# Four x buffers, value stores split over two stages, key rows zeroed on GpSimd, grouped queries turned in pieces of 256 columns

**Profile.** The page is one execution under the profiler, slowest core; times in us unless marked ns, Lnnn a source line. Parts: engine busy times, 40 slices in busy tenths (PEclk is TensorE's granted clock), DMA queues, the critical chain, the costliest instruction groups (busy, mean ns, idle before and its releaser), DMA issues.

```text
span 2276.7 us, 27969 instructions
## 1 busy us (share of the span) xinstructions
PE 2164.7 (95%) x11130; PEld 1849.9 (81%) x11130; DVE 1774.6 (78%) x1486; ACT 1440.2 (63%) x1323; POOL 289.5 (13%) x223
## 2 busy tenths in 40 slices
PE   7999899998991999999999999999999999999997
PEld 6887888887881888888888888888888888888886
DVE  4432879988436788888888888888888888888886
ACT  5221777666321676767767677676776767767674
POOL 2593650000003000000000000000000000000000
PEclk9999899999995999999999999999999999999999
DMA  6220340001327799999999999999999999999993
GB/s 172 75 56 18 75 105 17 1 1 37 118 71 300 266 370 353 406 358 392 371 354 407 356 393 371 351 405 361 389 372 349 406 354 400 368 352 402 357 395 102
DMA packets 174378, 615.02 MB, mean 270 GB/s; under 512 B 47912, under 2 KB 49064, under 8 KB 174120
## 3 DMA queue, kind: packets, MB, share of 16 engines
q1 hardware_dynamic: 169640, 596.45, 68.7%
q0 software_dynamic: 4608, 16.78, 2.8%
HBM read 594.31 MB, written 19.85 MB: 270 GB/s over the span
## 4 chain that ended last, share of the span: by engine, by line
PE 67%; DVE 2%; DMA 0%; issue 0%; POOL 0%; ACT 0%; DVEq 0%; POOLq 0%
PE e_acc L1564 65%; PE e_turn L1523 2%; PE e_turn L1516 1%; DVE e_idxs L1429 1%; DVE e_vals L1428 0%; DVE squares L1430 0%; DMA squares<-hn,e_idx 0%; PE e_turn L1504 0%; POOL out L1371 0%; DVE squares L1468 0%; DVE e_xl L1448 0%; ACT e_xh L1419 0%; DVE squares L1441 0%; PE e_turn L1497 0%; DVE squares L1437 0%
## 5 line engine op out<-in xcount | busy, mean ns | idle before, releaser
L1484 DVE TENSOR_TENSOR e_wl<-e_raw,e_wh 128x2816 fp32r<-128x2816 f32 (+1 forms) x414 | 1132.9, 2750 | 191.7 <-ACT e_wh L1406 187.8
L1406 ACT CAST e_wh<-e_raw 128x2816 fp32r<-128x2816 f32 (+1 forms) x432 | 990.8, 2298 | 287.7 <-PE e_acc L1564 277.2
L1564 PE MATMUL e_acc<-e_wh,e_xh 128*128 128x512 f32 (+1 forms) x1536 | 416.9, 379 | 1.6 <-DVE e_xl L1448 1.4
L1564 PE MATMUL e_acc<-e_wl,e_xh 128*128 128x512 f32 (+1 forms) x1536 | 411.1, 376 | 0.0
L1564 PE MATMUL e_acc<-e_wh,e_xl 128*128 128x512 f32 (+1 forms) x1536 | 410.5, 375 | 0.0
L1564 PEld LDWEIGHTS e_acc<-e_wh,e_xl 128*128 128x128 f32 x1536 | 282.6, 188 | 47.7
L1564 PEld LDWEIGHTS e_acc<-e_wh,e_xh 128*128 128x128 f32 x1536 | 276.4, 188 | 52.2 <-DVE e_wl L1484 8.9
L1564 PEld LDWEIGHTS e_acc<-e_wl,e_xh 128*128 128x128 f32 x1536 | 281.4, 188 | 45.2
L1371 POOL DMA_INDIRECT out<-squares,e_idx x16 | 56.0, 3497 | 1324.3 <-DVE squares L1468 1324.3
L1564 PE MATMUL e_acc<-e_wh,e_hh 128*128 128x512 f32 x704 | 224.3, 400 | 0.0
L1564 PE MATMUL e_acc<-e_wl,e_hh 128*128 128x512 f32 x704 | 218.0, 391 | 0.0
(11 more groups left out here) (171 smaller groups left out, 2473.6 us busy)
## 6 DMA issues: line engine op xcount, KB each, us to landing
e_raw<-in_w_gate SPq DMA_DIRECT2D x128, 1408.0 KB, 10.2
e_raw<-in_w_up SPq DMA_DIRECT2D x128, 1408.0 KB, 11.9
e_raw<-in_w_down SPq DMA_DIRECT2D x176, 1024.0 KB, 6.7
p_w<-in_w_in SPq DMA_DIRECT2D x32, 256.0 KB, 3.2
early<-in_x SPq DMA_DIRECT2D x8, 512.0 KB
a_vh<-vn SPq DMA_DIRECT2D x128, 32.0 KB
proj<-in_x SPq DMA_DIRECT2D x8, 512.0 KB
out<-proj SPq DMA_DIRECT2D x8, 512.0 KB
```

The lines of the kernel that those rows point to most:

```text
L1406: nc.scalar.copy(slot(wh[m % SPLIT], n_of(m)), slot(raw[m % RING], n_of(m))).then_inc(hi_ok, 1)
L1484: nc.vector.tensor_tensor(slot(wl[m % SPLIT], n_of(m)), slot(raw[m % RING], n_of(m)), slot(wh[m % SPLIT], n_of(m)).bitcast(F32), ALU.subtr ...
L1564: ins = nc.tensor.matmul(a[:, c, 0:cw], x[:, kt, :], w[m % SPLIT][:, base + c0:base + c0 + cw], start=(start and s == 0), stop=(stop and s ...
```

**Timings so far.**

| | before |
|---|---|
| time, median of 3 | 2281.08 us (2280.27 to 2284.84) |
| the profiled execution's own time | 2278.53 us |
| its span in the trace | 2276.7 us |
| TensorE busy | 2164.7 us (95%) |
| VectorE busy | 1774.6 us (78%) |
| ScalarE busy | 1440.2 us (63%) |
| GpSimd busy | 289.5 us (13%) |
| TensorE idle until DMA of x ended, first 60 us | 16.3 us in 6 waits, longest 9.0 |

**Computes.**

```python
u = rms_norm(x, norm1_g)                       # x: (1, 1024, 1024)
qa, ka, va, qb, kb, vb = split(u @ w_in)       # 3 x 512 columns, then 512, 128, 128
qa, ka, qb, kb = rms_norm of each head of 64
out_a = neighbourhood_attention(qa, ka, va)    # 8 heads, 16 x 64 grid, 8 x 16 window, bias
qb, kb = apply_rope(qb), apply_rope(kb)
out_b = softmax(qb kb^T / 8) vb                # 8 query heads, 2 key/value heads
x = x + concat(rms_norm(out_a), rms_norm(out_b)) @ w_out
x = x + expert_choice_ffn(rms_norm(x))         # 16 experts, each its top 128 tokens, 1024-2816-1024
```

**Patch.** The ring for x has four buffers instead of two. As buffers three and four lie over the rotation tables, those are loaded once all of x has been used. Stores 0 to 3 of the values are issued by the projection's SyncE program, stores 4 to 7 by the attention's. The loads of the first head's values signal on two semaphores: the first eight on one, the other eight on another, and the first step's weighing waits only for the first. The zeroing of `k2` moves from VectorE to GpSimd, one buffer ahead of the first masks, the other behind the first pieces. The grouped queries of all heads but the first come in four pieces of 256 columns in place of two of 512, in steps 4 to 7 of the head before; the keys of head 12 come at steps 0 of heads 10 and 11. A score waits for the piece that has its own tile, not for all pieces of the head.

```diff
--- before.py
+++ after.py
@@ -134,6 +134,7 @@
 NCHUNK = KD * len(GROUPS)
+XB = 4
 PIECES_IN = [(0, 0)] + [(n, i) for n in (1, 2, 3) for i in range(4)]
@@ -175,7 +176,7 @@
         sem = lambda name: ctx.enter_context(nc.semaphore(name))
-        xt = keep["early"][:, 0:2 * D].rearrange("p (b c) -> p b c", b=2)
+        xt = keep["early"][:].rearrange("p (b c) -> p b c", b=XB)
         cs = keep["early"][:, 2 * D:4 * D].rearrange("p (w k t c) -> p w k t c", w=2, k=2, c=HD)
...
@@ -251,10 +252,10 @@
             for t in range(NT):
-                if t >= 2:
-                    sp.wait_ge(squared, t - 1)
-                    sp.wait_ge(turned, 2 * (t - 1))
-                sp.dma_start(xt[:, t % 2, :], tile_rows(d["x"][0], t)).then_inc(x_in[t % 2], 16)
+                if t >= XB:
+                    sp.wait_ge(squared, t - XB + 1)
+                    sp.wait_ge(turned, 2 * (t - XB + 1))
+                sp.dma_start(xt[:, t % XB, :], tile_rows(d["x"][0], t)).then_inc(x_in[t % XB], 16)
                 if t == 0:
@@ -268,6 +269,8 @@
                 sp.dma_start(gq2[:], d["na_k_norm_g"].rearrange("o d -> d o")).then_inc(prep.gain_in, 16)
+            sp.wait_ge(squared, NT)
+            sp.wait_ge(turned, 2 * NT)
             for n in range(2):
@@ -280,7 +283,7 @@
                 load_raw(sp, d, keep["raw"], keep["raw_in"], h)
-            for t in range(NT):
+            for t in range(NT // 2):
                 sp.wait_ge(acc_dve if t % 2 else acc_act, 4 * (len(GROUPS) - 1) + t // 2 + 1)
...
...
@@ -496,9 +499,10 @@
         return [("qk", t, size) for t in range(0, NT, size)]
-    if j % 4:
-        return [("q", t, 4) for t in (0, 4)]
-    return [(what, t, 4) for t in (0, 4) for what in ("k", "q")]
+    if j == NH:
+        return [(what, t, 4) for t in (0, 4) for what in ("k", "q")]
+    keys = [] if j % 4 else [("k", 0, 4), ("k", 4, 4)]
+    return keys + [("q", t, 2) for t in range(0, NT, 2)]
 
@@ -517,23 +521,25 @@
     f = first_step(j - 1)
-    return (f - 2, f + 4, f - 1, f + 5) if j % 4 == 0 else (f + 4, f + 5)
+    return (() if j % 4 else (f - NT, f)) + (f + 4, f + 5, f + 6, f + 7)
 
...
     todo = sorted((slot, j, *piece) for j in range(2 * NH) for slot, piece in zip(slots_of(j), pieces_of(j)))
-    at, done, keyed = {}, [0] * (2 * NH + 1), [0] * (2 * NH + 1)
+    at, done, keyed, need = {}, [0] * (2 * NH + 1), [0] * (2 * NH + 1), {}
     m = 0
...
         done[j + 1:] = [n + 1] * (2 * NH - j)
+        for tile in range(t, t + size) if what == "q" else range(NT):
+            need[j, tile] = n + 1
         keyed[j + 1:] = [m] * (2 * NH - j)
-    return at, done, keyed
-
-
-PIECES, SPLIT_BY, KEYED_BY = plan_pieces()
+    return at, done, keyed, need
+
+
+PIECES, SPLIT_BY, KEYED_BY, NEEDED = plan_pieces()
 
...
@@ -613,10 +619,16 @@
                 for c, k0 in enumerate(KSTART):
+                    if h == 0 and c < 2:
+                        arrived = v_first
+                    else:
+                        arrived = v_in[h % 2]
                     for g in range(4):
                         src = d["vn"].rearrange("(g r q) e -> g r q e", g=4, r=4)[g, :, k0:k0 + KC, h * HD:(h + 1) * HD]
-                        sp.dma_start(vh[h % 2][:, c, g, :], src).then_inc(v_in[h % 2], 16)
-
+                        sp.dma_start(vh[h % 2][:, c, g, :], src).then_inc(arrived, 16)
+
+            for t in range(NT // 2, NT):
+                sp.dma_start(tile_rows(d["vn"], t), proj[:, t, NV0:NV0 + 512]).then_inc(keep["v_out"], 16)
             sp.wait_ge(keep["v_out"], 16 * NT)
@@ -661,12 +673,16 @@
 
+            nc.gpsimd.memset(k2[0][HD:P, :].bitcast(F32), 0.0).then_inc(k2_zero, 1)
+            pool.wait_ge(k2_zero, 1)
             pool.wait_ge(keep["mask_in"], 16)
...
                 double(*piece, masks)
+            nc.gpsimd.memset(k2[1][HD:P, :].bitcast(F32), 0.0).then_inc(k2_zero, 1)
+            pool.wait_ge(k2_zero, 2)
             for v in range(2, NVAR):
@@ -706,8 +722,12 @@
                 if s == 0:
-                    pe.wait_ge(qk_split, SPLIT_BY[j + 1])
                     pe.wait_ge(dup_ok, KEYED_BY[j + 1])
+                if s == 0 and j < 2:
+                    pe.wait_ge(k2_zero, j + 1)
+                for t in tiles(g):
+                    if s == 0 or j >= NH:
+                        pe.wait_ge(qk_split, NEEDED[j, t])
                 wait(pe, exped if g - 2 >= 4 * NH else maxed, units(g - 1) if g >= 2 else 0)
@@ -740,8 +760,11 @@
                 if j < NH:
+                    if s == 0 and j == 0:
+                        pe.wait_ge(v_first, 16 * 8)
+                    elif s == 0 or j == 0:
+                        pe.wait_ge(v_in[j % 2], 16 * (16 * (j // 2) + (16 if j % 2 else 8)))
                     if s == 0:
-                        pe.wait_ge(v_in[j % 2], 16 * 16 * (j // 2 + 1))
                         wait(pe, o_free, j)
@@ -764,11 +787,11 @@
 
-            def turn_back(j, half):
+            def turn_back(j, half, pieces):
 
...
                     pe.wait_ge(fold_ok, 1)
-                    pe.wait_ge(qk_split, SPLIT_BY[min(j + 1, 2 * NH - 1) + 1])
+                    pe.wait_ge(qk_split, pieces)
                 pe.wait_ge(added, NT * (j - NH) + 4 * half + 4)
...
@@ -792,7 +814,7 @@
             for half in range(2):
-                turn_back(2 * NH - 1, half)
+                turn_back(2 * NH - 1, half, SPLIT_BY[2 * NH])
 
@@ -896,9 +918,6 @@
 
-            for b in range(2):
-                ins = nc.vector.memset(k2[b][HD:P, :].bitcast(F32), 0.0)
-            ins.then_inc(k2_zero, 1)
             for piece in PIECES[-1]:
```

More of the change, by code:

```diff
@@ L192, in project @@
         bank = [ps(f"p_bank{b}", [P, 512]) for b in range(8)]
-        x_in = [sem(f"p_x_in{b}") for b in range(2)]
+        x_in = [sem(f"p_x_in{b}") for b in range(XB)]
         ident_in, gain_in = sem("p_ident_in"), sem("p_gain_in")
@@ L366, in _ @@
             for t in range(NT):
-                act.wait_ge(x_in[t % 2], 16 * (t // 2 + 1))
+                act.wait_ge(x_in[t % XB], 16 * (t // XB + 1))
                 if t:
                     act.wait_ge(squared, t)
-                nc.scalar.activation(sq[:], xt[:, t % 2, :], ACT.Square, accum_out=ss[:, t:t + 1]).then_inc(squared, 1)
+                nc.scalar.activation(sq[:], xt[:, t % XB, :], ACT.Square, accum_out=ss[:, t:t + 1]).then_inc(squared, 1)
                 for h in range(2):
@@ L467, in _ @@
                         pe.wait_ge(ident_in, 16)
-                    pe.wait_ge(x_in[t % 2], 16 * (t // 2 + 1))
+                    pe.wait_ge(x_in[t % XB], 16 * (t // XB + 1))
                     for h in range(2):
@@ L473, in _ @@
                             ins = nc.tensor.transpose(bank[(2 * t + h) % 4][:, k * P:(k + 1) * P],
-                                                      xt[:, t % 2, (4 * h + k) * P:(4 * h + k + 1) * P], ident[:])
+                                                      xt[:, t % XB, (4 * h + k) * P:(4 * h + k + 1) * P], ident[:])
                         ins.then_inc(turned, 1)
@@ L566, in attend @@
         lpsum = ps("a_l", [P, 512])
-        v_in = [sem(f"a_v_in{b}") for b in range(2)]
+        v_in, v_first = [sem(f"a_v_in{b}") for b in range(2)], sem("a_v_first")
         k2_zero = sem("a_k2_zero")
@@ L779, in _ @@
                 load(*piece)
-            pe.wait_ge(k2_zero, 1)
             score(0)
@@ L785, in _ @@
                 if j > NH and s in (1, 2):
-                    turn_back(j - 1, s - 1)
+                    turn_back(j - 1, s - 1, sum(len(PIECES[at]) for at in PIECES if at < g))
                 if g + 2 < NSTEP:
```

**Effect.** New time over old: 0.9978, so close to no change.

| | before | after |
|---|---|---|
| time, median of 14 | 2280.53 us (2276.96 to 2284.84) | 2275.90 us (2274.18 to 2278.45) |
| ratio | | 0.9978, 95% interval 0.9970 to 0.9985 |
| profiled execution: own time, span | 2278.53, 2276.7 us | 2275.35, 2273.6 us |
| GpSimd idle ahead of adding the bias of the third to the eighth head, 245 to 345 us | 22.8 us in 6 waits, the first 2.9 | 24.8 us in 6 waits, the first 6.6 |

The changed kernel is faster by 4.6 us (the interval says 3.4 to 6.8). The forecast was 9.5 us. The three gaps are read one after the other.

What follows compares the result with a forecast made beforehand. The long expert stage was taken as bound by the tensor engine and untouched; gains before it of 3.5 + 3 + 3 = 9.5 us gave 2271.5 us, range 2265 to 2277.

Steps and rivals of the forecast that it cites:

- The three gaps: Three idle stretches of TensorE before the expert stage, claimed to give 3.5, 3 and 3 us, all taken as kept.
- the start: Transposes of the last x tiles: four buffers bring the spacing to about 3.8 us, over four tiles some 3.5 us less.
- the grouped heads: Seven head switches where scores wait for queries, 6.4 us in all: pieces of 256 remove the wait, counted 3 us.
- The boundary: Before the attention's first transpose: four stores left behind bring it 4 us earlier, of which 3 us were counted as kept.
- the second weighing: First attention head: it waits for the other eight value loads, coming near 246 us instead of 248.9.
- GpSimd's zeroing: Zeroing moved to GpSimd: claimed to delay the doubled keys and third mask by about 1 us each, into slack.
- what is gained ahead of the experts is kept: Stages behind the gaps: everything there waits for the attention, so what the gaps give was taken as kept.

**Why the prediction was right in direction and range, and twice too large in its sum.**

Measured outcome and main cause. The kernel went from 2280.53 to 2275.90 us, 4.6 us less, because three stretches ahead of the experts became shorter. Counted over the traces of eight executions (the kernel before twice, the changed kernel, its three parts alone, and two kernels with bias loads left out), the start gives 2.2 us (first value store at 217.1 us on average with four x buffers, 219.3 with two), the neighbourhood stage 2.3 us and the grouped heads 1.5 us. That is 6.0 us, inside the interval of 3.4 to 6.8. Alone, the ring of four, the split stores with the moved zeroing, and the small pieces timed 2.3, 0.7 and 1.1 us less than the kernel before (by their ratios), the last two not clear of noise. The forecast was 9.5 us less, 2271.5 us with a range of 2265 to 2277: direction and range held, the size was twice the measured one.

The start, where loads issued two tiles earlier were to give 3.5 us, gave 2.2 (2.4, counted over the tiles that it bears on). The mechanism is right and so is the spacing of 3.8 us: with four buffers the tiles follow at 3.75 us and no tile from the third on waits. Mis-sized was what it was compared with: one execution in which the two-buffer loads made TensorE wait 3.0 us. In four others of that ring it waited 0.9 to 2.2 us. From the third tile to the eighth the two-buffer ring took 22.6 us in the trace that the forecast was made from and 21.2 on average, the ring of four 18.7 us each time. Against its own trace the forecast would have been right (3.8 us); the load's arrival differs from execution to execution, and that trace had the longest waits.

The boundary, where leaving four stores to the next stage was to bring the first transpose 4 us forward and keep 3 of them, gave 4.5 at the first transpose (all counted from the first value store), 4.4 at the end of the first head and 2.3 at the end of the eighth. The 4 us were half a microsecond short because the last eviction was taken near 225.8 us, and it ends at 225.0. This step failed in its reason, though its size is near: "3 us" counted the second weighing, and assumed that what the first head has, the later ones keep. They do not, because the stage hangs on SyncE's queue: it issues 24 loads a head, 12.75 us of them back to back, while the engines can do a head in 11.8 us. The loads start 13.5 to 13.8 us after the first value store in all eight traces, split or not, since they wait until all eight stores have landed, and the eighth is issued no earlier with the split (its issue ends 8.5 to 8.9 us after the first begins, in either). So the engines come earlier to a queue that does not, and wait there for the bias rows: ahead of the third head's, GpSimd stands 6.6 and 7.0 us in the two split kernels and 1.8 to 3.2 without the split. With the bias loads of six heads taken away, the seven heads after the first take 82.8 us in both kernels, and the split keeps its whole 4.7 us. The 2.3 us that stay with all loads are the queue's too: the last eviction comes 22.2 us after the queue turns to the eighth head's values, in all six traces, and with the split it turns to them 2.3 us sooner. About 1.0 us of that is a stop that it makes at the third head while the first is not yet weighed; for the other 1.3, issues that take a little less each, no run gives the reason. The Trainium skill, Perfetto Trace Analysis, section What "DMA-bound" means, lists the sequencer of the issuing engine as a bound of its own, seen as a track of solid slices; the trace agrees: SyncE's rows join without a gap from 264.2 to 324.4 us, while the 16 DMA engines are busy 33% of that time.

The grouped heads, where small query pieces were to give 3 us, gave 1.5. The wait that was to go has gone (6.4 us in seven waits before, none after). The step that failed is the move of the key pieces of head 12, which came with the change and for which the prediction counted nothing. In the kernel before both pieces lie in one grouped head, which takes 27.5 us in place of 26.9; after, they lie in two, which take 27.6 each where the others take 26.5. That is 2.2 us in place of 0.6, so 1.6 us are lost, and without them the gain would be 3.1 us, close to the forecast. The trace shows most of the 2.2 us: in each of these two heads TensorE stands 0.9 us until VectorE has read the key piece out of the memory that TensorE writes next (VectorE ends at 390.22 us, the matmul starts at 390.33). No run left the keys in their old place, so this cause is read from the trace and not tried. The price of four pieces on VectorE is real as well: an instruction over 512 columns takes 744 ns and one over 256 takes 476, not half, so the 12 large ones in six heads (8.9 us) became 24 small ones (11.4 us). And part of the wait came back in front of VectorE's other work: TensorE's weight loads wait 9.4 us in 21 stretches for VectorE's sums of the weighed values, where the kernel before has 1.7 us in 2, and the 8.1 us that they waited for the queries are gone. A head without keys gains 0.4 us, where its wait was 0.9. The Trainium skill, Perfetto Trace Analysis, section Optimizing Scalar/DVE Operations, gives about 125 ns of fixed cost for a VectorE operation on PSUM and says that the profiled time is about twice that, which would be an estimate of 250 ns; the line through 744 and 476 ns leaves 208 ns, which agrees roughly.

GpSimd's zeroing was forecast as harmless, and no trace speaks against it: a memset takes 0.95 us there (0.91 on VectorE), and the first scores of the changed kernel come 226.09 - 220.93 = 5.2 us after the first transpose, in the kernel before 235.30 - 229.83 = 5.5. It was not tried alone.

That what is gained ahead of the experts is kept, the prediction took for granted. The two first traces seem to say otherwise: 7.1 us apart at the last grouped eviction, 3.1 at the end. The stretch behind is the same program in all eight traces and takes 1720.5 to 1725.3 us; the first trace of before had 1721.2 and that of after the largest. The kernel before differs from itself by 2.3 us there. The changed kernel without its bias loads, the same program there, took 1721.2. So those 4 us are for the most part a draw of two executions and no price of the change; a price of up to some 1 us is not excluded, and would fit that the three stretches add up to 6.0 us where the medians of 14 say 4.6.

**What to carry to other kernels.**

Before counting a gap in front of a stage as gain, look for the queue that sets the stage's pace, and ask whether that queue starts earlier too: here a DMA-issuing engine whose rows join without a gap was the bound, with the DMA engines busy 33% of the time and TensorE 96%. An instruction cut in two buys earlier data with a cost (744 ns became twice 476), and on an engine busy at 90% a part of that comes back as waits. Price every part of a change that moves work, also the one that only makes room for another: the moved key pieces cost half of what the small query pieces gave. Size a wait from more than one execution when it hangs on the arrival of a load, and read a small difference from stretches of the trace, not from the ends of two spans.

**What was not expected of the hardware.**

A load of 32 KB from DRAM costs SyncE 8.79/16 = 0.55 us to issue, one of 36 to 45 KB of bias rows 3.88/8 = 0.49 us, a value store of 256 KB 1.06 to 1.12 us when eight are issued in a row (8.83/8 = 1.10 in the first trace of before), and 0.83 to 0.95 in rows of four.

An expert stage that is 95 us of gapless TensorE work for each expert takes now 94.97 to 95.04 and now 95.21 to 95.29 us in the two traces of before (one of the changed kernel took 95.56), and in the second trace of before the two come by turns. What makes it change is open.
